# Attention: the inverse softmax sums, repeated over 128 columns by VectorE and turned by one transpose

### What is the reference?

```python
def gqa_attend(q, k, v):
    s = jnp.einsum('bqhgd,bkhd->bhgqk', q, k).astype(F32) * (q.shape[-1] ** -0.5)
    p = jax.nn.softmax(s, axis=-1).astype(v.dtype)
    o = jnp.einsum('bhgqk,bkhd->bqhgd', p, v)
    return o.reshape(*o.shape[:2], -1)
...
        s_loc = jnp.einsum('bqhd,bqkhd->bhqk', qi, kg).astype(F32) * scale + rpb_flat[:, bi].astype(F32)[None]
        s_ctx = jnp.einsum('bqhd,bchd->bhqc', qi, kc).astype(F32) * scale
        p = jax.nn.softmax(jnp.concatenate([s_loc, s_ctx], axis=-1), axis=-1).astype(v.dtype)
```

### What was edited?

VectorE's reciprocal no longer inverts two sums per query in place. It reads each sum repeated over 64 columns and writes 128 x 128 inverse sums into `invs`, which lies in a buffer of an earlier stage; it stands behind the product with the output of p-2 instead of ahead of it. TensorE turns `invs` by one transpose in place of the two products with the identity (each of which runs as two passes).

```diff
+        invs = gex[:, 0:4, :, :].rearrange("p t h n -> p (t h n)")
...
                         pe.wait_ge(*dve_done.at("rsum", l, p - 2))
-                        for u in range(2):
-                            inv = stat[:, 2 * ((p - 2) % 4) + u, 1:2]
-                            last = mm(PS[3][HD * u:HD * u + HD, 512 + P:512 + 2 * P], inv.to_broadcast([P, HD]), ident,
-                                      start=True, stop=True)
-                        last.then_inc(*pe_done.mark("O", l, p - 2))
+                        tr(PS[3][:, 512 + P:512 + 2 * P], invs, ident).then_inc(*pe_done.mark("O", l, p - 2))
...
-                    if 1 <= p <= len(work):
-                        sums = stat[:, 2 * ((p - 1) % 4):2 * ((p - 1) % 4) + 2, 1:2]
-                        dve.wait_ge(*act_done.at("exp", l, p - 1, 1))
-                        V.reciprocal(sums, sums).then_inc(*dve_done.mark("rsum", l, p - 1))
                     if p >= 2:
...
                         V.tensor_tensor(o, ps, inv, ALU.mult).then_inc(*dve_done.mark("o", l, p - 2))
+                    if 1 <= p <= len(work):
+                        sums = stat[:, 2 * ((p - 1) % 4):2 * ((p - 1) % 4) + 2, 1:2]
+                        dve.wait_ge(*act_done.at("exp", l, p - 1, 1))
+                        V.reciprocal(invs.rearrange("p (u e) -> p u e", u=2), sums.to_broadcast([P, 2, HD]))\
+                            .then_inc(*dve_done.mark("rsum", l, p - 1))
```

### What does the profiler show before the change?

How to read it: one execution, slowest core, us unless ns; L and a number is a source line. 1 busy time by engine, 2 the same in 40 slices (tenths; PEclk the granted TensorE clock), 3 DMA queues, 4 the chain that set the end, 5 groups by cost and what they waited for, 6 DMA issues and landing times. The chain is left out here.

```text
span 2981.0 us, 57501 instructions
## 1 busy us (share of the span) xinstructions
PE 2845.9 (95%) x24887; PEld 2450.6 (82%) x24887; DVE 1147.6 (38%) x1791; ACT 1056.0 (35%) x1803; POOL 1046.7 (35%) x721
## 2 busy tenths in 40 slices
PE   6999999988999999999999999899999999999999
PEld 5878888866799988899999877788777788878887
DVE  3854432355711123422222377434235622242223
ACT  4543332245622223322222265433226532343223
POOL 3334543302133332222222233455321344434443
PEclk8999999999999999999999999999999999999999
DMA  7215322200022221222212131422210034323332
GB/s 257 62 30 195 127 73 73 60 19 9 4 66 65 88 88 57 68 66 65 64 59 65 55 99 43 144 88 69 76 43 4 24 96 138 106 85 92 99 99 78
DMA packets 306026, 230.88 MB, mean 77 GB/s; under 512 B 25264, under 2 KB 277616, under 8 KB 304880
## 3 DMA queue, kind: packets, MB, share of 16 engines
q1 hardware_dynamic: 299152, 202.48, 22.6%
q0 software_dynamic: 3776, 17.91, 1.7%
q10 hardware_dynamic: 2848, 6.82, 0.6%
HBM read 216.17 MB, written 11.98 MB: 77 GB/s over the span
## 5 line engine op out<-in xcount | busy, mean ns | idle before, releaser
L2265 POOL TENSOR_TENSOR wl<-wring,wh 128x1024 fp32r<-128x1024 f32 (+1 forms) x310 | 721.1, 2328 | 1332.3 <-ACT wh L1340 1327.9
L486 PE MATMUL ps<-hh,wh 128*128 128x496 f32 (+2 forms) x2168 | 769.1, 355 | 6.9 <-DVE R L2112 3.5
L488 PE MATMUL ps<-hh,wl 128*128 128x496 f32 (+2 forms) x2168 | 758.5, 350 | 0.0
L487 PE MATMUL ps<-hl,wh 128*128 128x496 f32 (+2 forms) x2168 | 758.5, 350 | 0.0
L1340 ACT ACTIVATE wh<-wring 128x1024 fp32r<-128x1024 f32 (+1 forms) x310 | 306.0, 988 | 445.7 <-PE ps L488 422.5
L486 PEld LDWEIGHTS ps<-hh,wh 128*128 128x128 f32 x2168 | 409.0, 189 | 65.1 <-issue 6.1
L487 PEld LDWEIGHTS ps<-hl,wh 128*128 128x128 f32 x2168 | 409.2, 189 | 52.2 <-issue 3.4
L488 PEld LDWEIGHTS ps<-hh,wl 128*128 128x128 f32 x2168 | 408.7, 189 | 49.7
L488 PE MATMUL ps<-fh,wl 128*128 128x496 f32 (+2 forms) x744 | 262.8, 353 | 0.0
L487 PE MATMUL ps<-fl,wh 128*128 128x496 f32 (+2 forms) x744 | 262.8, 353 | 0.0
L486 PE MATMUL ps<-fh,wh 128*128 128x496 f32 (+2 forms) x744 | 262.8, 353 | 0.0
(11 more groups left out here) (322 smaller groups left out, 4271.7 us busy)
## 6 DMA issues: line engine op xcount, KB each, us to landing
wring<-in_w_ffn SPq DMA_DIRECT2D x128, 512.0 KB, 3.6
wring<-in_w_in SPq DMA_DIRECT2D x110, 512.0 KB, 3.6
wboth<-in_w_mod SPq DMA_DIRECT2D x80, 512.0 KB, 5.4
wring<-in_w_branch SPq DMA_DIRECT2D x32, 256.0 KB, 2.6
wring<-in_w_out SPq DMA_DIRECT2D x16, 512.0 KB, 4.1
x_store<-R POOLq DMA_DIRECT2D x2, 3072.0 KB, 9.1
R<-x_store POOLq DMA_DIRECT2D x2, 3072.0 KB, 11.1
wring<-in_w_in SPq DMA_DIRECT2D x16, 256.0 KB, 4.0
```

The source lines that it names most:

```text
L486: mm(ps[:, t0:t1], ahk, rh[:, k, t0:t1], start=(k == 0), stop=False)
L487: mm(ps[:, t0:t1], ahk, rl[:, k, t0:t1], start=False, stop=False)
L488: last = mm(ps[:, t0:t1], alk, rh[:, k, t0:t1], start=False, stop=(k == kn - 1))
L2265: G.tensor_tensor(slot_view(wl, n % NSPL, l, name, i), w, slot_view(wh, n % NSPL, l, name, i).bitcast(F32), ALU.subtract)\
```

### How fast was the old version?

| | before |
|---|---|
| median of 3 runs (range) | 2981.44 us (2979.11 to 2982.89) |
| the profiled execution's own time, and its span | 2982.8 us, 2981.0 us |
| TensorE (PE) busy | 2845.9 us (95%) |
| TensorE weight loads (PEld) busy | 2450.6 us (82%) |
| VectorE (DVE) busy | 1147.6 us (38%) |
| ScalarE (ACT) busy | 1056.0 us (35%) |
| GpSimd (POOL) busy | 1046.7 us (35%) |

### Faster or slower?

The kernel now needs 0.82% more time.

The changed kernel took 3009.32 us (median of 4 runs, 3006.89 to 3010.92) against 2982.16 us (4 runs): 1.0082 times the time before, 95% interval 1.0065 to 1.0100. It is slower by about 27 us.

The account below looks back on a forecast made before the run. VectorE was to limit window steps, its reciprocal to delay global steps' copy. Window 17.6, global 6.4, context 2, drains 1.6, less 1 where transposes end last: about 26 us more, 3007 us, range 2998 to 3015.

Parts of the forecast that it names:

- The reciprocal's length: VectorE's new 128 x 128 reciprocal: result size sets its time, about 0.8 us more per head pair, 80 times.
- Window steps: 32 window pairs over latents: VectorE, idle only 0.25 us, becomes the limit; about 0.55 us per step, 17.6 us in all.
- Window attention of layer 0: Layer 0's window pairs, not forecast separately: latent pairs 0.55 us per step; context pairs counted among 16 costing 2 us.
- the context steps: The 16 context pairs: shorter maxima and copies leave VectorE room, but the chain through the copy grows; 2 us for them.
- Global steps: 32 global-attention pairs over latents: reciprocal delays the probability copy beyond 0.68 us of slack; 0.2 us per step, 6.4 in all.
- TensorE's saving: Four TensorE passes become one transpose: 0.2 us less per pair, lost behind VectorE in window steps, useless in global steps.
- The place: Reciprocal moved from idle time before the output product to between it and the copy; global steps lose 0.2 us each.
- The drains: The two drains of attention: the last reciprocal delays the last copy; 1.6 us for both.

### Why was the prediction nearly right, and which of its terms were not?

In this part a window step is one of the neighbourhood mixer (B) and a global step one of the mixer over all keys (A); each handles one pair of heads and one block of 128 queries. The time came out at 3009 us where 3007 was forecast, within the range. The main cause is the one forecast: VectorE's reciprocal over 128 columns takes 0.943 us where the one over 2 columns took 0.155, and VectorE had little room for the 0.79 us in each of 80 steps. With the two sums inverted by the short reciprocal at its old place and a copy that repeats the result, the transpose kept, attention took 298.9 us against 323.1 as changed and 297.8 before, and the kernel 2985.6 us (1.0004 times before, 0.9992 to 1.0015).

- **The reciprocal's length, about 0.8 us more, because the number of results counts and not that the input repeats.** Right: 0.943 us, where the kernel's other reciprocals of 128 elements, which read 128 separate inputs, take 0.951 to 0.954. From 2 to 128 elements the row grows by 0.788 us, 6.3 ns for each further element. The Trainium skill's "VectorE: DVE Perf Modes" ("First, the fixed hardware budget") describes the reciprocal as an iterative divide with a repeat count of 8; an estimate from it, 8 cycles per element at the page's 0.96 GHz, would be 8.3 ns. The rows agree that it is far slower than a copy (128 elements in 0.22 us), and the measured 6.3 ns decides on the size.
- **Window steps: 0.55 us each, since VectorE idles only 0.25 us.** The mechanism was right, the size too large: in layer 1 a step went from 3.33 to 3.77 us, 0.44 more. VectorE had more room than its idle time shows. Before, the probability copy took 0.68 us of its step; with the next instruction ready to start, that one begins 0.54 us after the copy's start (2377.84 to 2378.38). The overlap of 0.14 us was slack that a row "idle before" does not show; with it, 0.79 less 0.25 less 0.14 is 0.40 of the 0.44 us.
- **Window attention of layer 0.** Taken as the same 0.55 us for full steps and next to nothing for the context steps: 2.2 us and a little per six steps (a head pair's four latent and two context blocks). Measured 2.8 (18.71 to 21.52). Here a loop that the prediction counted too low sets most steps: output product, transpose, inverse copy, multiplication, reciprocal, probability copy, next output product, about 3.5 us round, while VectorE idles over a microsecond. This offset the overestimate in layer 1.
- **Global steps: 0.2 us each, and nothing for TensorE's saving, because TensorE waits for the exponentials at the head of each step.** The cost was right, the second half failed. Steps went from 4.63 to 4.74 us on average, 0.11. But with the long reciprocal back at its old place, ahead of the output multiplication, they took 4.53 us, as with the short one: the transpose does save 0.10 us per step there, and the place of the reciprocal costs 0.21. Before, TensorE's products followed each other without a pause through the whole 4.63 us, so TensorE set the step; the exponentials and their sums ended 0.16 us before the scores began (2248.57 and 2248.73 us) and were only nearly as late. The saving itself was put at 0.2 us: from the inverse sums to the transposes of the probabilities it is 0.15 (0.32 to 0.17), but the new transpose begins 0.10 us later behind the output product (1.46 us after its start, not 1.36), and 0.10 is left of all.
- **The place.** That the new reciprocal stands between the output multiplication and the copy that the next output product needs was named as the cost of the global steps only. With the long reciprocal back at its old place and two buffers of inverse sums in turn, the kernel took 2995.5 us (1.0040 times before): the place made 11.4 of the 25.3 us lost in attention, 6.9 of them in global steps. Most of the rest remained in window steps; in layer 1 VectorE fills them (3.73 us each).
- **The transpose in place of two products.** With the long reciprocal and the two products, the kernel took 3007.6 us (1.0085, 1.0067 to 1.0103): the transpose neither caused the loss nor gave back what could be measured in the whole.

- **The drains: 0.8 us for each layer.** Too small: the last two steps grew from 4.05 to 6.20 us in layer 0, where the clock also fell, and from 5.83 to 6.99 in layer 1.

So the total owes its closeness in part to luck, errors that offset each other. For layer 1 the terms are 12.8 us (12.0 for its 32 steps and one drain), and 8.05 were measured; for layer 0 they leave 13.8 of the 26.6 us that all terms add up to, and 17.3 were measured.

### What carries over to other kernels?

The reciprocal here was paid per result (0.155 us for 2, 0.943 us for 128): invert the few values first, and repeat them with a copy or with an operand that broadcasts, as the kernel before does in its products. Before work moves between engines, add up the receiving engine's step, not its share of the whole (VectorE was busy 38% of the whole, but all but 0.25 of the 3.33 us of a window step). And an instruction with slack belongs where its engine waits anyway; with two buffers of inverse sums the long reciprocal could stand there, which took back about half of the loss. None of the kernels tried was faster than the one before.

### What did the runs show of the hardware that was not expected?

In the kernel with the short reciprocal and the copy, VectorE's 128 x 128 copy within SBUF took 0.215 to 0.792 us. The five of 80 that begin within a run of GpSimd additions (such a run takes 3.58 us for six) took 0.59 to 0.79 us; nearly all others took about 0.22. The Trainium skill's "SBUF — State Buffer" ("Terms") states that VectorE and GpSimd share a pair of SBUF ports and that the loser of it blocks; this case's rows fit that, in one kernel. The long reciprocal of the changed kernel stayed at 0.941 to 0.944 us throughout.

TensorE's granted clock fell at the end of attention in the profiled execution of the changed kernel. The rows give a stretch in us and its length; busy us and instructions of TensorE, its weight loads, VectorE, ScalarE and GpSimd; then the granted clock (0.50 is the 1.2 GHz level, 1.00 the 2.4 GHz one; a value between is a mean of both), the DMA share and GB/s. Two stretches of layer 0, one of layer 1:

```profile
824.00:828.00 4.00, 1.94 (x13) 1.11 (x11) 1.70 (x4) 0.88 (x3) 0.00 (x0) 0.61 0.00 0
...
828.00:832.00 4.00, 3.92 (x10) 3.23 (x11) 3.09 (x5) 3.94 (x5) 0.00 (x0) 0.53 0.00 0
...
2391.00:2395.00 4.00, 3.36 (x8) 2.68 (x9) 2.79 (x5) 3.40 (x6) 0.10 (x1) 0.58 0.00 0
```

In layer 0 the fall lies inside the last step: TensorE was busy 0.94 of the 2 us from 822 to 824 at 1.00, then 0.41 us of the next at 0.96, and from 825 us on the clock was 0.50. The same places before, 813 to 817 and 2368 to 2372 us, were at 1.00. By an estimate at most 2.6 us in layer 0 and 1.6 in layer 1 go there (half of TensorE's busy time at 0.50, about 5.2 and 3.2 us); the stretch between the layers' attention, which holds most of the first, kept its length all the same. The kernel with the long reciprocal and the two products showed 1.00 in both places and took the same time as a whole, so this is not the cause of the loss. Nor are such falls special to the change: each of the five profiles has at least four of them in and around attention, the kernel before two of them at 736 to 740 us (0.50) and 2313 to 2315 us (0.52). Whether the longer pauses moved them, or where they fall is chance, was not tried.
